# Gathers paced by TensorE's block count, and half of the one-hot work moved to ScalarE

## The chip, the core and the metric

The kernel runs on one core of one Trainium2 chip. The time is the device time of one launch in microseconds (us); lower is better. A core has five engines that run their own instruction streams side by side and meet only at semaphores: TensorE (PE, matmuls, with its weight loads shown as PEld), VectorE (DVE), ScalarE (ACT), GpSimd (POOL) and SyncE (SP), and 16 DMA engines that serve the queues of SP and of POOL.

## The reference, cut to what matters

One decoder layer on 256 tokens of width 1024, with attention first and then PEER, a retrieval over 16384 experts of one neuron each. The change lies in PEER:

```
q = (h @ wq).reshape(T, 8, 2, 128)
s1, s2 = scores of both halves against 128 sub-keys each
v1, i1 = top_k(s1, 16); v2, i2 = top_k(s2, 16)
sc, ci = top_k(v1[..., :, None] + v2[..., None, :] (256 sums), 16)
e = i1[ci // 16] * 128 + i2[ci % 16]
g = softmax(sc)
act = gelu(einsum('td,thkd->thk', h, exp_u[e]))
w = g * act
out = einsum('thk,thkd->td', w, exp_v[e])
```

So each token picks 8 x 16 = 128 experts out of 16384, and the layer then adds the gated result (gate2(c), a 1024 x 1024 product with a vector) and ends with an RMSNorm.

## The kernel before

**Two ways for two sets of tokens.** For 176 tokens (MANY) every expert is computed. The first product has 128 blocks (BLOCKS); block n multiplies one 512 KB piece of `peer_u` (`raw<-in_u_t`) with the tokens, 8 matmuls of 128x176 in `u_block` (each is recorded as two), and ScalarE's gelu of the result goes to `act[:, n, :]`. Then `act` is multiplied by a gate that is zero for unchosen experts. The second product has 128 blocks too; `v_block` multiplies a 512 KB piece of `peer_v` (`raw<-in_v_b`) with `act[:, n, :]`. For the other 80 tokens the 128 chosen rows of each are gathered: 80 indirect transfers of 512 KB from `u_rows` and 80 from `v_rows` (tiles `rows`, 10 slots, gather i into `slot_of(i)`). VectorE takes a dot product of each gathered u tile (`dot`) and adds each gathered v tile, weighted, to a sum (`weigh_rows`).

**The transfers.** SP streams the 256 blocks in order through 5 buffers (`raw`): load n waits until TensorE has used block n-5 (`block_used`). From v block 63 (G2_LOAD) on it puts one of the 8 pieces of the second gate's weights (`g2_w`, 512 KB each) behind each v block. POOL issues the gathers; gather i waits only until VectorE has finished with the tile that was in its slot (`rows_used`).

**The gating period.** After u block 56 (GATE_AT), every third block TensorE builds the gates of 8 tokens (`gates(g)`, 22 groups, 16 matmuls of 128x128): one-hot rows of the first key (`oh1`) times one-hot rows of the second key scaled with the gate value. The gate value is split in a high part and a low part in f16 (`part_h`), so `oh2g` has two halves, e = 0 and 1. VectorE makes `oh2`, `oh1` and both halves of `oh2g` in `onehots(g)`. In `gate_acts(g)` it multiplies the blocks that are there already; ScalarE copies the gates for later blocks in `keep_gates(g)`, and `late(n)` on VectorE applies them after gelu n. Between these, `some_dots` fits in two dots in each period of three blocks.

**Order.** Every stream is written out by hand; the constants at the file's head (GATE_AT, EVERY = 3, EARLY, G2_LOAD and so on) set at which block each piece of work stands.

**The end.** TensorE keeps the last 4 v blocks back (LAST), sums the few tokens with `few_sums`, finishes the 8 chunks one by one, and turns each back (`to_rows`); VectorE and ScalarE do the residual and the norm on three column pieces (PIECES).

Of the kernel before, what the change touches and what calls it, by code (L numbers as in the profile page):

```python
# [15 lines left out]
P = 128  # L16
# [28 lines left out]
EARLY = 12  # L45
# [7 lines left out]
EXP_AT = 46  # L53
SORT_SKIP = 2
TURN_AT = 52
GATE_AT = 56
# [7 lines left out]
G2_LOAD = 63  # L64
G2_SUM = 60
G2_ROW = 100
G2_GATE = 76
# [25 lines left out]
def hybrid_peer_layer(nc, x, c_col, c_row, rel_t, w_mod, w_gate, cols, b_row, lam, final_g,  # L93
                      w_in, w_out, wq, keys_t, u_t, u_rows, v_b, out):
    base = (nc.sbuf_base + 31) // 32 * 32
    with ExitStack() as ctx:
# [74 lines left out]
        idx = at("idx", R[4] + 2048, [P, TILES], U32)  # L171
        gate_few = at("gate_few", R[4] + 2128, [P, TILES])
# [31 lines left out]
        def sm(name, shape):  # L204
# [81 lines left out]
            sem, ("second_ready", "onehot_ready", "gates_ready", "gates_used", "gates_out"))  # L286
        lines_moved = sem("lines_moved")
# [108 lines left out]
        def _(sp):  # L396
# [59 lines left out]
            for n in range(STREAM):  # L456
                if n >= RAW:
                    sp.wait_ge(block_used, n - RAW + 1)
                sp.dma_start(raw[n % RAW][:, :], u_t[n] if n < BLOCKS else v_b[n - BLOCKS]
                             ).then_inc(raw_full[n % RAW], 16)  # L460
                if 0 <= n - BLOCKS - G2_LOAD < DC:

                    c = n - BLOCKS - G2_LOAD
                    sp.dma_start(g2_w[:, c, :], w_gate[1][:, c, :]).then_inc(shift_in[c], 16)
# [10 lines left out]
        def _(pool):  # L475
# [46 lines left out]
            for i in range(GATHERS):  # L522
# [8 lines left out]
                k = i % TILES  # L531
                nc.gpsimd.indirect_dma_start(out=rows[slot_of(i)][:, :], out_offset=None,  # L532
# [5 lines left out]
        def _(sc):  # L538
# [218 lines left out]

            for n in range(1, BLOCKS + 1):
# [5 lines left out]
                if group_at(n - 2 - GATE_AT) is not None:  # L764
                    keep_gates(group_at(n - 2 - GATE_AT))
                if n == EXP_AT:
                    for t in range(TT):
                        sc.wait_ge(gate_max, t + 1)
                        nc.scalar.activation(gate[:, 1 - t, :, :], gate[:, 1 - t, :, :], ACT.Exp).then_inc(gate_exp, 1)
# [25 lines left out]
        def _(pe):  # L795
# [383 lines left out]
            def gates(g):  # L1179

                pe.wait_ge(onehot_ready, g + 1)
                if g >= 2:
                    pe.wait_ge(gates_out, g - 1)
# [81 lines left out]
            for c in range(DC):  # L1265
# [7 lines left out]
                if c == DC - 2:  # L1273
                    pe.wait_ge(chunk_out, DC - 2)
                    few_sums(2)
# [5 lines left out]
        def _(ve):  # L1281
# [399 lines left out]
            def dot_in_sort():  # L1681

                places[0] += 1
                if places[0] > SORT_SKIP and dotted[0] < EARLY:
                    some_dots(1)
# [43 lines left out]
            def onehots(g):  # L1729

                if g >= 1:
                    ve.wait_ge(gates_ready, g)
                def rows(of):
# [40 lines left out]
            link(nc.vector.tensor_tensor(part_h[:, 1, :], chosenT[:, 2, :], part_h[:, 0, :], ALU.subtract))  # L1774
            onehots(0)
            some_dots(BEFORE_GATES)
            for n in range(GATE_AT + 1, BLOCKS + 2):
# [3 lines left out]
                if g is not None:  # L1781
# [3 lines left out]
                    else:  # L1785
                        some_dots(2)
                else:
                    some_dots(1)
# [8 lines left out]
            for i in range(TILES, GATHERS):  # L1797
# [12 lines left out]
            for k, cols in enumerate(PIECES):  # L1810
# [4 lines left out]
                nc.vector.tensor_tensor(xs[:, :, cols], xs[:, :, cols], peer[:, :, cols], ALU.add).then_inc(x2_ready, 1)  # L1815
                ve.wait_ge(x2_ready, k + 1)
                nc.vector.tensor_tensor(peer[:, :, cols], xs[:, :, cols], spread(final_gb[:, cols], 1, TT), ALU.mult
                                        ).then_inc(weighed, 1)
                if k == 1:
                    ve.wait_ge(squared, 1 + TT + 2 * TT)  # L1820
                    link(nc.vector.tensor_tensor(sq[:, 2, :], sq_cols[:, :, 0], sq_cols[:, :, 1], ALU.add))
                    nc.vector.tensor_scalar(sq[:, 2, :], sq[:, 2, :], EPS, None, ALU.add).then_inc(var_ready, 1)
# [60 lines left out]
```

## Time and profile before

| | |
|---|---|
| median of 3 runs | 897.26 us (895.4 to 900.44) |
| profiled execution | 894.99 us, of which the span of the trace is 893.2 us |
| PE busy | 854.6 us (96%), PEld 811.9 us (91%) |
| DVE busy | 552.8 us (62%) |
| ACT busy | 172.3 us (19%) |
| POOL busy | 191.7 us (21%) |
| HBM read | 275.50 MB, 310 GB/s over the span |
| first product's matmuls (L1175) | 311.0 us |
| second product's matmuls (L1204) | 326.5 us |

Each row of a timeline has its start and length in us from the span's start, then the engine, the line, the operation with its tiles (output <- input), the number of instructions, and in brackets how long the engine had been idle and who ended that. Rows of the view by windows have the stretch, its length, the busy time of the engine with its count of instructions, the granted TensorE clock (1.00 is 2.4 GHz, 0.50 is 1.2 GHz), the share of time in which the DMA engines were busy, and their rate in GB/s. A matmul's end is modelled, and a row's length holds some 0.16 us in which the next one already runs: TensorE's rows can look back to back while each starts a little late.

### The profile page before, as it was taken

The numbers are of one execution on the slowest core, as the hardware profiler recorded it, in microseconds if no ns is written. First come the engines' busy times: TensorE is split into PE (matmuls) and PEld (weight loads), VectorE is DVE, ScalarE is ACT, GpSimd is POOL, SyncE is SP. The second block draws the span as 40 slices with busy tenths as digits, with TensorE's granted clock in tenths as the row PEclk, the third lists the DMA queues.
The fourth block names the chain that finished last, engine by engine and source line by source line (L and its number), as shares of the span: only waits on it lengthen the run. The fifth ranks groups of instructions, "written<-read, shape, count | busy, mean of one in ns | idle before, by whom it ended". The sixth has DMA issues, their size and how long they took to land.

```text
span 893.2 us, 14368 instructions
## 1 busy us (share of the span) xinstructions
PE 854.6 (96%) x5750; PEld 811.9 (91%) x5750; DVE 552.8 (62%) x1114; ACT 172.3 (19%) x452; POOL 191.7 (21%) x200
## 2 busy tenths in 40 slices
PE   6999998999999999999999999999999669999996
PEld 4988888999999999999999999899999659999994
DVE  5959888638998986778777867554454574002004
ACT  4463576432111121111111110000000000000003
POOL 2000000000022136222333257333333341000000
PEclk9999999999999999999999999999999989999998
DMA  9998780605879979999999999999999999766761
GB/s 348 374 407 325 300 374 24 283 1 166 254 226 387 333 252 405 408 358 327 322 318 323 332 372 409 409 409 409 409 409 409 409 409 405 238 220 204 221 213 47
DMA packets 72612, 277.93 MB, mean 311 GB/s; under 512 B 8193, under 2 KB 10481, under 8 KB 71266
## 3 DMA queue, kind: packets, MB, share of 16 engines
q1 hardware_dynamic: 48626, 191.52, 57.7%
q0 software_dynamic: 23920, 85.49, 25.5%
q8 instruction: 46, 0.75, 0.3%
q14 instruction: 20, 0.16, 0.1%
HBM read 275.50 MB, written 1.48 MB: 310 GB/s over the span
## 4 chain that ended last, share of the span: by engine, by line
PE 86%; DMA 8%; DVE 4%; ACT 1%; issue 1%; another core or an unknown queue 0%; SPq 0%; ACTq 0%; DVEq 0%
PE banks L1175 33%; PE banks L1204 32%; DMA raw<-in_v_b 6%; PE banks L911 3%; PE banks L844 2%; PE banks L1187 2%; PE banks L864 2%; PE banks L907 1%; PE banks L849 1%; DMA raw<-in_u_t 1%; PE banks L980 1%; DVE sc_w L1327 1%; PE banks L820 1%; PE banks L1164 1%; PE banks L880 1%
## 5 line engine op out<-in xcount | busy, mean ns | idle before, releaser
L1204 PE MATMUL banks<-act,raw 128*128 128x176 f32 x2048 | 326.5, 320 | 16.0 <-DMA raw<-in_v_b 16.0
L1204 PEld LDWEIGHTS banks<-act,raw 128*128 128x128 f32 x2048 | 311.7, 193 | 30.5 <-DMA raw<-in_v_b 28.3
L1175 PE MATMUL banks<-hT,raw 128*128 128x176 f32 x2048 | 311.0, 313 | 1.4 <-DMA raw<-in_u_t 1.4
L1175 PEld LDWEIGHTS banks<-hT,raw 128*128 128x128 f32 x2048 | 305.5, 190 | 1.6 <-DMA raw<-in_u_t 1.6
L532 POOL DMA_INDIRECT rows<-in_u_rows,idx x80 | 96.4, 1205 | 158.7 <-DVE dots L1628 144.0
L1650 DVE SCALAR_TENSOR_TENSOR sum_pair<-rows,weight,sum_pair 128x1024 f32<-128x1024 f32 x63 | 80.9, 1284 | 78.9 <-DMA rows<-in_v_b,idx 78.8
L532 POOL DMA_INDIRECT rows<-in_v_b,idx x80 | 83.2, 1040 | 114.3 <-DVE sum_pair L1650 97.6
L1628 DVE CUSTOM_DVE_ANT_0 rows<-rows,h_pair 128x1024 f32<-128x1024 f32 x64 | 78.0, 1221 | 5.5 <-DMA rows<-in_u_rows,idx 5.2
L777 ACT ACTIVATE turned<-banks 128x176 f32<-128x176 f32 x8 | 2.5, 315 | 322.9 <-PE banks L1204 322.9
L737 ACT ACTIVATE act<-banks 128x176 f32<-128x176 f32 (+21 forms) x120 | 33.1, 276 | 117.8 <-PE banks L1175 113.6
L1761 DVE TENSOR_TENSOR act<-gelu_out,act 128x176 f32<-128x176 f32 (+21 forms) x71 | 18.4, 260 | 48.3 <-ACT act L737 43.0
L735 ACT ACTIVATE gelu_out<-banks 128x176 f32<-128x176 f32 (+21 forms) x71 | 18.0, 253 | 156.8 <-PE banks L1175 149.7
L498 POOL DMA_DIRECT2D h_lines<-h_stage x1 | 0.5, 531 | 210.0 <-ACT h_stage L762 210.0
L1814 DVE TENSOR_TENSOR peer<-banks,g2b 128x512 f32<-128x512 f32 (+1 forms) x3 | 2.6, 867 | 60.7 <-PE banks L1231 60.7
L1614 DVE TENSOR_TENSOR g2b<-banks,g2b 128x1024 f32<-128x1024 f32 x1 | 1.2, 1225 | 59.0 <-PE banks L813 59.0
L1743 DVE TENSOR_TENSOR oh2g<-oh,part_h 128x1024 f16<-128x1024 f16 x44 | 28.3, 685 | 0.0
L1187 PE MATMUL banks<-oh2g,oh 128*128 128x128 f16 x352 | 23.8, 218 | 0.5 <-DVE oh2g L1743 0.5
L1650 DVE SCALAR_TENSOR_TENSOR sum_spread<-rows,weight,sum_spread 128x1024 f32<-128x1024 f32 x15 | 19.2, 1283 | 6.9 <-DMA rows<-in_v_b,idx 6.3
L1187 PEld LDWEIGHTS banks<-oh2g,oh 128*128 128x128 f16 x352 | 21.9, 97 | 1.8 <-DVE oh2g L1743 0.7
L844 PE MATMUL banks<-h2r,high 128*128 128x512 f32 x96 | 22.9, 391 | 0.0
L911 PE MATMUL banks<-hT,win 128*128 128x256 f32 x88 | 22.2, 404 | 0.0
L1628 DVE CUSTOM_DVE_ANT_0 rows<-rows,h_spread 128x1024 f32<-128x1024 f32 x16 | 18.9, 1222 | 4.5 <-DMA rows<-in_u_rows,idx 4.5
(255 smaller groups left out, 883.7 us busy)
## 6 DMA issues: line engine op xcount, KB each, us to landing
raw<-in_u_t SPq DMA_DIRECT2D x128, 512.0 KB
raw<-in_v_b SPq DMA_DIRECT2D x128, 512.0 KB
wq<-in_wq SPq DMA_DIRECT2D x2, 4096.0 KB, 17.9
sh_w<-in_w_mod SPq DMA_DIRECT2D x8, 512.0 KB, 14.3
sc_w<-in_w_mod SPq DMA_DIRECT2D x8, 512.0 KB, 13.5
win<-in_w_in SPq DMA_DIRECT2D x8, 512.0 KB, 14.2
win<-in_w_in SPq DMA_DIRECT2D x1, 4096.0 KB, 20.8
sc_w<-in_w_mod SPq DMA_DIRECT2D x2, 2048.0 KB, 23.3
```

The costliest lines, as they stand in the source:

```text
L532: nc.gpsimd.indirect_dma_start(out=rows[slot_of(i)][:, :], out_offset=None, in_=u_rows if i < TILES else v_rows, in_offset=bass.IndirectOf ...
L735: last = nc.scalar.activation(gelu_out[:, n % 2, 0:before], bank[4 + n % 2][:, 0:before], ACT.Gelu)
L737: last = nc.scalar.activation(act[:, n, before:MANY], bank[4 + n % 2][:, before:MANY], ACT.Gelu)
L844: nc.tensor.matmul(both, high[:, c, e * P:(e + 1) * P], h2r[:, :, c, :], start=(c == 0), stop=False, skip_group_check=True)
L911: last = nc.tensor.matmul(out, full[name][:, c, col + e * P:col + (e + 1) * P], hT[:, c, :], start=(first and c == 0 and e == 0), stop=(c ...
L1175: last = nc.tensor.matmul(dst, raw[n % RAW][:, c * P:(c + 1) * P], hT[:, c, 0:MANY], start=(c == 0), stop=(c == DC - 1))
L1187: last = nc.tensor.matmul(out, oh1[:, k // PT, :, k % PT], oh2g[:, e, k // PT, :, k % PT], start=(e == 0), stop=(e == GP - 1))
L1204: return nc.tensor.matmul(chunk_place(c), raw[(BLOCKS + j) % RAW][:, c * P:(c + 1) * P], act[:, j, :], start=(j == 0 and c < 4), stop=(j = ...
L1628: nc.vector.tensor_tensor_reduce(out=tile, in0=tile, in1=h2_pair[:, :] if i < PAIRED else h2_spread[:, :], scale=1.0, scalar=0.0, op0=ALU. ...
L1650: ins = nc.vector.scalar_tensor_tensor(out=total[:, :], in0=tile, scalar=weight[:, k:k + 1], in1=total[:, :], op0=ALU.mult, op1=ALU.add)
L1743: last = nc.vector.tensor_tensor(oh2g[:, e, :, :, :], oh2[:, :, :, :], rows(part_h[:, e, :]), ALU.mult)
L1761: nc.vector.tensor_tensor(act[:, n, 0:before], gelu_out[:, n % 2, 0:before], act[:, n, 0:before], ALU.mult).then_inc(late_act, 1)
```

## The change

Four things move.

1. **Pacing.** From the eleventh v gather on (AHEAD = 10), POOL also waits for TensorE's block count: the gather of v tile k waits until v block int((k - 10) x 1.45) is about to start. The loads of `g2_w` start at v block 24 and come every 8 blocks, and VectorE's sum over them stands at every sixth weighed tile from tile 32 on. TensorE's two matmul pairs for it move from v block 100 to 108.
2. **The low half to ScalarE.** VectorE no longer makes `oh2g[:, 1]`. ScalarE makes it in `low_onehots(g, half)`, one ACTIVATE of 128x128 for each of the 8 tokens, scaled with a column of `part_low`, in two halves of four. TensorE's `gates(g)` waits for both (`low_ready`), besides `onehot_ready`.
3. **Dots.** One more dot stands in each gating period (three instead of two), and 13 instead of 12 in the sort (EARLY is 14, but there are 13 places); GATE_AT and TURN_AT and EXP_AT go up by one block.
4. **The end.** `few_sums(2)` stands one chunk later, and VectorE's sum of the first two pieces' squares moves behind the third piece's residual.

```
-EARLY = 12
+EARLY = 14
-EXP_AT = 46
+EXP_AT = 47
-TURN_AT = 52
-GATE_AT = 56
+TURN_AT = 53
+GATE_AT = 57
-G2_LOAD = 63
-G2_SUM = 60
-G2_ROW = 100
-G2_GATE = 76
+G2_LOAD = 24
+G2_SUM = 32
+G2_ROW = 108
+AHEAD = 10
+PACE = 1.45
...
+                since = n - BLOCKS - G2_LOAD
+                if 0 <= since < 8 * DC and since % 8 == 0:
+                    c = since // 8
                     sp.dma_start(g2_w[:, c, :], w_gate[1][:, c, :]).then_inc(shift_in[c], 16)
...
+                if i >= TILES + AHEAD:
+                    pool.wait_ge(block_used, BLOCKS + int((k - AHEAD) * PACE))
...
+            def low_onehots(g, half):
+                sc.wait_ge(second_ready, g + 1)
+                if g == 0 and half == 0:
+                    sc.wait_ge(cT_out, TT + 1)
+                if g >= 1 and half == 0:
+                    sc.wait_ge(gates_ready, g)
+                for k in range(half * GT // 2, (half + 1) * GT // 2):
+                    t = g * GT + k
+                    last = nc.scalar.activation(oh2g[:, 1, k // PT, :, k % PT], oh2[:, k // PT, :, k % PT], ACT.Copy,
+                                                scale=part_low[:, t:t + 1])
+                last.then_inc(low_ready, 1)
...
             for n in range(1, BLOCKS + 1):
                 gelu(n - 1)
...
                 if group_at(n - 2 - GATE_AT) is not None:
                     keep_gates(group_at(n - 2 - GATE_AT))
+                for half in range(2):
+                    g = group_at(n - half - 2 - GATE_AT + EVERY)
+                    if g is not None:
+                        low_onehots(g, half)
...
             def gates(g):
                 pe.wait_ge(onehot_ready, g + 1)
+                pe.wait_ge(low_ready, 2 * (g + 1))
...
-                if c == DC - 2:
+                if c == DC - 1:
                     pe.wait_ge(chunk_out, DC - 2)
                     few_sums(2)
...
                 ve.wait_ge(second_ready, g + 1)
-                for e in range(GP):
-                    last = nc.vector.tensor_tensor(oh2g[:, e, :, :, :], oh2[:, :, :, :], rows(part_h[:, e, :]), ALU.mult)
-                last.then_inc(onehot_ready, 1)
+                nc.vector.tensor_tensor(oh2g[:, 0, :, :, :], oh2[:, :, :, :], rows(part_h[:, 0, :]), ALU.mult
+                                        ).then_inc(onehot_ready, 1)
...
-                    some_dots(1)
+                    some_dots(2 if n % EVERY == GATE_AT % EVERY else 1)
...
-                if G2_SUM <= k < G2_SUM + DC:
-                    gate_sum(acc_g2, "g2", g2_w, range(k - G2_SUM, k - G2_SUM + 1))
-                if k == G2_GATE:
-                    second_gate()
+                if 0 <= k - G2_SUM < 6 * DC and (k - G2_SUM) % 6 == 0:
+                    c = (k - G2_SUM) // 6
+                    gate_sum(acc_g2, "g2", g2_w, range(c, c + 1))
+            second_gate()
```

**ScalarE, the first gating periods.** Before, from `keep_gates(0)` (L746) on: a gelu is the pair L735 (tokens that are gated already) and L737 (the rest), three gelus to a period.

```order
L746 ACTIVATE act<-banks 128x71x8 [waits lines_moved,gates_used]
L735 ACTIVATE gelu_out<-banks 128x8 [waits block_used]
L737 ACTIVATE act<-banks 128x168
L735 ACTIVATE gelu_out<-banks 128x8 [waits late_act,block_used]
L737 ACTIVATE act<-banks 128x168
L735 ACTIVATE gelu_out<-banks 128x16 [waits late_act,block_used]
L737 ACTIVATE act<-banks 128x160
L746 ACTIVATE act<-banks 128x68x8 [waits gates_used]
```

After, from `keep_gates(0)` (L752) on; the gelu pair is L741 and L743, and L773 is `low_onehots`, one row for the first instruction of a half and one for the other three.

```order
L752 ACTIVATE act<-banks 128x70x8 [waits lines_moved,gates_used]
L773 ACTIVATE oh2g<-oh_156,part_low 128x128 [waits gates_ready,second_ready]
L773 ACTIVATE oh2g<-oh_156,part_low 128x128 x3
L741 ACTIVATE gelu_out<-banks 128x8 [waits block_used]
L743 ACTIVATE act<-banks 128x168
L773 ACTIVATE oh2g<-oh_156,part_low 128x128 [waits second_ready]
L773 ACTIVATE oh2g<-oh_156,part_low 128x128 x3
L741 ACTIVATE gelu_out<-banks 128x8 [waits late_act,block_used]
L743 ACTIVATE act<-banks 128x168
```

The first half stands behind `keep_gates(0)`, that is behind the gelu of block 58. The second half stands behind one more gelu (the pair before it), that of block 59, which waits for `block_used` of that block.

**TensorE, the group of gates after block 59 of the change** (block 58 before). Before, L1175 is `u_block` and L1187 is `gates`:

```order
L1175 MATMUL banks<-hT,raw_130 128x176 [waits act_out,raw_full2]
L1175 MATMUL banks<-hT,raw_130 128x176 x7
L1175 MATMUL banks<-hT,raw_131 128x176 [waits act_out,raw_full3]
L1175 MATMUL banks<-hT,raw_131 128x176 x7
L1187 MATMUL banks<-oh2g,oh_158 128x128 [waits onehot_ready]
L1187 MATMUL banks<-oh2g,oh_158 128x128 x15
```

After, with L1198 and L1211 in their places:

```order
L1198 MATMUL banks<-hT,raw_131 128x176 [waits act_out,raw_full3]
L1198 MATMUL banks<-hT,raw_131 128x176 x7
L1198 MATMUL banks<-hT,raw_132 128x176 [waits act_out,raw_full4]
L1198 MATMUL banks<-hT,raw_132 128x176 x7
L1211 MATMUL banks<-oh2g,oh_159 128x128 [waits low_ready,onehot_ready]
L1211 MATMUL banks<-oh2g,oh_159 128x128 x15
```

The same stream, with the one more wait on ScalarE (`low_ready`) at the head of the 16 matmuls. The block just ahead of it is the one whose gelu stands in front of ScalarE's second half.

**SP, the second product.** Before, where the loads of `g_w` (the tile `g2_w`) begin:

```order
L459 DMA raw_128<-in_v_b 128x1024 [waits block_used]
L459 DMA raw_129<-in_v_b 128x1024 [waits block_used]
L464 DMA g_w<-in_w_gate 128x1024
L459 DMA raw_130<-in_v_b 128x1024 [waits block_used]
L464 DMA g_w<-in_w_gate 128x1024
L459 DMA raw_131<-in_v_b 128x1024 [waits block_used]
```

After:

```order
L462 DMA raw_130<-in_v_b 128x1024 [waits block_used]
L468 DMA g_w<-in_w_gate 128x1024
L462 DMA raw_131<-in_v_b 128x1024 [waits block_used]
L462 DMA raw_132<-in_v_b 128x1024 [waits block_used]
L462 DMA raw_128<-in_v_b 128x1024 [waits block_used]
L462 DMA raw_129<-in_v_b 128x1024 [waits block_used]
L462 DMA raw_130<-in_v_b 128x1024 [waits block_used]
L462 DMA raw_131<-in_v_b 128x1024 [waits block_used]
L462 DMA raw_132<-in_v_b 128x1024 [waits block_used]
L462 DMA raw_128<-in_v_b 128x1024 [waits block_used]
L468 DMA g_w<-in_w_gate 128x1024
```

A load of `g_w` stood behind each of 8 blocks in a row; now 8 blocks lie between two of them, and they begin 39 blocks sooner.

## Rows read from the trace of the kernel before

**Rows 1.** TensorE by windows (columns as told above), gating period and three stretches behind.

```profile
340.10:512.40 172.30, 171.85 (x1362) 1.00 0.95 348
533.90:698.10 164.20, 163.04 (x1026) 1.00 1.03 409
698.10:736.50 38.40, 23.57 (x113) 0.87 1.03 409
736.50:866.50 130.00, 129.99 (x853) 0.99 0.76 253
```

**Rows 2.** TensorE's timeline in the second product.

```profile
533.95 45.22 PE L1204 MATMUL banks<-act,raw 128*128 128x176 f32 x288
580.31 117.80 PE L1204 MATMUL banks<-act,raw 128*128 128x176 f32 x736 [1.14 <-DMA raw<-in_v_b]
700.68 2.65 PE L1204 MATMUL banks<-act,raw 128*128 128x176 f32 x16 [2.57 <-DMA raw<-in_v_b]
705.80 4.31 PE L1204 MATMUL banks<-act,raw 128*128 128x176 f32 x16 [2.47 <-DMA raw<-in_v_b]
736.51 73.55 PE L1204 MATMUL banks<-act,raw 128*128 128x176 f32 x480 [2.46 <-DMA raw<-in_v_b]
811.61 55.06 PE L1204 MATMUL banks<-act,raw 128*128 128x176 f32 x368
```

**Rows 3.** Line L459 (SP's block loads): who waited for it, us and times.

```profile
  PEld banks L1204: 28.3, 62
```

**Rows 4.** VectorE's timeline, one weighed v tile of some sixty.

```profile
588.93 1.28 DVE L1650 SCALAR_TENSOR_TENSOR sum_pair<-rows,weight,sum_pair 128x1024 f32<-128x1024 f32 x1 [1.28 <-DMA rows<-in_v_b,idx]
```

**Rows 5.** TensorE's timeline, one gating period, and a later group of gates.

```profile
382.33 7.37 PE L1175 MATMUL banks<-hT,raw 128*128 128x176 f32 x48
389.55 1.08 PE L1187 MATMUL banks<-oh2g,oh 128*128 128x128 f16 x16
...
503.37 1.08 PE L1187 MATMUL banks<-oh2g,oh 128*128 128x128 f16 x16
```

**Rows 6.** ScalarE's timeline, the same period.

```profile
387.36 0.21 ACT L735 ACTIVATE gelu_out<-banks 128x48 f32<-128x48 f32 x1 [2.01 <-PE banks L1175]
387.47 0.27 ACT L737 ACTIVATE act<-banks 128x128 f32<-128x128 f32 x1
387.62 0.55 ACT L746 ACTIVATE act<-banks 128x448 f32<-128x448 f32 x1
389.75 0.21 ACT L735 ACTIVATE gelu_out<-banks 128x48 f32<-128x48 f32 x1 [1.57 <-PE banks L1175]
```

**Rows 7.** ScalarE's timeline, operations with and without a scale read from a column.

```profile
9.83 2.56 ACT L560 ACTIVATE nat<-xs,rstd 128x512 f32<-128x512 f32 x4 [0.46 <-DVE rstd L1364]
37.78 0.61 ACT L645 ACTIVATE win1a_high<-win1a 128x512 fp32r<-128x512 f32 x1
38.30 0.55 ACT L636 ACTIVATE hT<-banks,a 128x256 f32<-128x256 f32 x1
```

**Rows 8.** Line L560: minimum, median, maximum in ns.

```profile
L560 ACT ACTIVATE nat<-xs,rstd x4: 706/706/722, 9.8 to 11.7; 128x512 f32<-128x512 f32 x4
```

**Rows 9.** Timeline of all engines, TensorE's weight load released by ScalarE.

```profile
883.62 0.32 ACT L777 ACTIVATE turned<-banks 128x176 f32<-128x176 f32 x1 [1.80 <-PE banks L1204]
...
883.99 0.14 PEld L1230 LDWEIGHTS banks<-ident,turned 128*128 128x128 f32 x1 [0.21 <-ACT turned L777]
```

**Rows 10.** VectorE's timeline, a late gating period.

```profile
501.66 1.28 DVE L1743 TENSOR_TENSOR oh2g<-oh,part_h 128x1024 f16<-128x1024 f16 x2
...
503.10 1.22 DVE L1628 CUSTOM_DVE_ANT_0 rows<-rows,h_pair 128x1024 f32<-128x1024 f32 x1
...
507.33 0.32 DVE L1761 TENSOR_TENSOR act<-gelu_out,act 128x160 f32<-128x160 f32 x1 [1.62 <-ACT act L737]
```

**Rows 11.** VectorE's timeline, the end.

```profile
884.76 0.16 DVE L1821 TENSOR_TENSOR sq<-sq_cols 128x2 f32<-128x2 f32 x1 [0.39 <-ACT end_junk L755]
...
885.04 0.68 DVE L1814 TENSOR_TENSOR peer<-banks,g2b 128x512 f32<-128x512 f32 x1
```

More of the change, by code:

```diff
@@ L171, in hybrid_peer_layer @@
         idx = at("idx", R[4] + 2048, [P, TILES], U32)
+        part_low = at("part_low", R[4] + 2816, [P, MANY])
         gate_few = at("gate_few", R[4] + 2128, [P, TILES])
@@ L286, in hybrid_peer_layer @@
             sem, ("second_ready", "onehot_ready", "gates_ready", "gates_used", "gates_out"))
+        low_ready = sem("low_ready")
         lines_moved = sem("lines_moved")
@@ L460, in _ @@
                              ).then_inc(raw_full[n % RAW], 16)
-                if 0 <= n - BLOCKS - G2_LOAD < DC:
-                    c = n - BLOCKS - G2_LOAD
+                since = n - BLOCKS - G2_LOAD
+                if 0 <= since < 8 * DC and since % 8 == 0:
+                    c = since // 8
                     sp.dma_start(g2_w[:, c, :], w_gate[1][:, c, :]).then_inc(shift_in[c], 16)
@@ L1684, in dot_in_sort @@
                 if places[0] > SORT_SKIP and dotted[0] < EARLY:
-                    some_dots(1)
+                    some_dots(min(1, EARLY - dotted[0]))
             for n, t in enumerate((1, 0)):
@@ L1732, in onehots @@
                     ve.wait_ge(gates_ready, g)
+                    ve.wait_ge(low_ready, 2 * g)
                 def rows(of):
@@ L1773, in _ @@
             link(nc.vector.tensor_copy(part_h[:, 0, :], chosenT[:, 2, :]))
-            link(nc.vector.tensor_tensor(part_h[:, 1, :], chosenT[:, 2, :], part_h[:, 0, :], ALU.subtract))
+            nc.vector.tensor_tensor(part_low[:, :], chosenT[:, 2, :], part_h[:, 0, :], ALU.subtract).then_inc(cT_out, 1)
             onehots(0)
@@ L1784, in _ @@
                         onehots(g + 1)
-                    else:
-                        some_dots(2)
+                elif n > GATE_AT + EVERY * NG:
+                    some_dots(2)
                 else:
-                    some_dots(1)
+                    some_dots(2 if n % EVERY == GATE_AT % EVERY else 1)
             some_dots(TILES)
@@ L1815, in _ @@
                 nc.vector.tensor_tensor(xs[:, :, cols], xs[:, :, cols], peer[:, :, cols], ALU.add).then_inc(x2_ready, 1)
+                if k == 2:
+                    ve.wait_ge(squared, 1 + TT + 2 * TT)
+                    link(nc.vector.tensor_tensor(sq[:, 2, :], sq_cols[:, :, 0], sq_cols[:, :, 1], ALU.add))
+                    nc.vector.tensor_scalar(sq[:, 2, :], sq[:, 2, :], EPS, None, ALU.add).then_inc(var_ready, 1)
                 ve.wait_ge(x2_ready, k + 1)
@@ L1818, in _ @@
                                         ).then_inc(weighed, 1)
[L1819 to L1822, printed above, removed]
             ve.wait_ge(rooted, 6)
```

## Prediction, made before the changed kernel was run

> **What bounds the kernel now.** I read the windows first, then TensorE's timeline, then who waits for whom. In the gating period TensorE is the bound: it is busy 171.85 of 172.30 us at full clock, with the DMA engines at 348 GB/s [rows 1]. One period is three blocks and a group of gates: 382.33 to 389.55 is 7.22 us, and the gates' 1.08 less the 0.16 that overlaps is 0.92, with no idle time noted [rows 5]. So whatever is added ahead of TensorE here is paid in full, and the slack of VectorE and ScalarE is worth nothing by itself.
>
> In the second product the bound is elsewhere. A block at full speed takes (55.06 - 0.16) / 23 = 2.39 us: these are the 23 blocks from 811.61 on, which end at 866.5 (16 records make a block) [rows 2]. But the first 64 blocks (x288 and x736) take 164.2 us, 2.57 each, although TensorE looks busy all the time: there the DMA engines stand at 409 GB/s [rows 1, 2]. The reader sees the reason in SP's line: TensorE's weight loads waited 62 times, 28.3 us, for a block's landing [rows 3], which the matmuls' row of one idle gap doesn't show. VectorE meanwhile takes a v tile every 1.28 + 1.28 us and waits half of that for the gather [rows 4]. A block and a gather in 2.56 us are 2 x 524,288 bytes, which is 409 GB/s: the two queues share the engines half and half, and a queue that has only its own half gets 2.56 us per transfer where TensorE wants one every 2.39. Then come the `g2_w` loads: seven blocks take from 698.1 to 736.51, 5.5 us each, since SP's half now holds a block and a `g2_w` piece by turns, and the clock is 0.87 on average [rows 1, 2]. Once the gathers are through, at about 740, the DMA engines have room and TensorE is the bound again (129.99 of 130.00 us, 253 GB/s) [rows 1].
>
> **What the pacing gives back.** From 533.95 to 866.50 are 332.55 us. At full speed it is 124 x 2.39 = 296.4, and the two pairs of matmuls for the gate 1.7 (809.9 to 811.61 [rows 2]): 298.1. The loss is 34.4: 64 x 0.17 = 11 beside the gathers, 38.4 - 7 x 2.39 = 21.7 with the `g2_w` loads, and some 1.7 in the slow block at 736.51 (the first of the 30 there).
>
> With the change, one block brings 1/1.45 = 0.69 gathers and, from block 24 to 80, an eighth of a `g2_w` piece. That is 1.69 x 0.524 MB in 2.39 us, 371 GB/s, and 1.815 x 0.524 / 2.39 = 398 GB/s with the pieces, both under 409. SP's share, 1.125 transfers or 247 GB/s, may exceed the half as POOL's 151 GB/s leaves 258. Five buffers give a load four blocks, 9.6 us, to land. So I take the full 34.4. The u gathers end earlier too: 17 dots before the first group and three in each period are 80 after 21 periods, at block 120, so the first ten v tiles lie ready and the last is asked for at block int(69 x 1.45) = 100. Its 80 weighings at 1.28 us [rows 4] fit in easily, with the gate at block 108. If the 97% is too tight, the bound is what the shares in the 64 blocks show: 0.17 us for each of blocks 24 to 80 and up to one transfer, 1.28 us at the full rate, for each of the 8 pieces: 9.5 + 10 = 20 us given back less.
>
> By the Trainium skill (DMA: Bandwidth & Descriptors, the opening table) a core gets some 358 GB/s of HBM. The rule speaks against this change: blocks 24 to 80 would take 0.952 / 358 = 2.66 us and the others up to 100 take 2.47, 19 us more. This trace disagrees: it reads 409 GB/s from HBM for 200 us [rows 1], and the measurement decides.
>
> **What the low half costs.** Here I expect most of the gain to go. Gates g stand behind block 56 + 3g, and the second half of their low one-hots stands on ScalarE behind the gelu of just that block. The gelu waits for the block's end. So TensorE, which is done with the block, waits for the gelu and four ACTIVATEs, 22 times, and everything behind it in its queue waits too. Before, only `onehot_ready` was waited for, and VectorE gave it in time: at 502.94 for gates at 503.37 [rows 5, 10]. The wait, step by step:
> - block's end to the gelu's start: 389.55 to 389.75, 0.20 us [rows 5, 6];
> - the gelu pair until the next may start: 387.36 to 387.62, 0.26 [rows 6];
> - four ACTIVATEs of 128x128 whose scale is read from a column. The trace has none of this width. With a column as scale, 512 wide, one takes 0.71 us [rows 8] and four take 2.56, so a further one costs 0.62 [rows 7]; without, 0.61 and 0.52 (37.78 to 38.30). The column costs 0.10. A column of output costs (0.55 - 0.27) / 320 = 0.87 ns [rows 6], so at 128 wide it is 0.71 - 0.33 = 0.38, the next 0.29 later: 3 x 0.29 + 0.38 = 1.25;
> - ScalarE's end to TensorE's load: 883.94 to 883.99, 0.05 [rows 9].
>
> The sum is 1.76, and with the first weight load uncovered 1.8: 22 x 1.8 = 39.6 us. The ends: with the plain 128-wide ACTIVATE, 0.27 and a pitch of 0.15 (387.47 to 387.62), four take 0.72, the wait is 1.23 and the sum 27; with the 512-wide row unscaled, four take 2.56 and the sum is 68. I take 1.8, near the lower end, because ScalarE's rows grow evenly with width.
>
> **The rest.** VectorE loses 0.60 (half of 1.28) and gains a dot of 1.15 in each period; in a late period it waits 1.62 us for ScalarE in front of `late` [rows 10], which hides the 0.55, and the high half is ready 0.6 us sooner than both halves were. Without the cover it would cost 22 x 0.55 = 12. ScalarE's first half lies in the 1.57 to 2.01 us in which it waits for TensorE [rows 6]. u stream and gathers need 6 transfers in a period, 7.7 us at 409 GB/s, against 8.1 (9.9 with the wait): at most nothing. The turn is one block later (2.39 us) for VectorE's one dot more (1.2) ahead of it: nothing. At the end VectorE starts its third piece at 885.04, behind small operations that waited for ScalarE from 884.37 on [rows 11]; without them it can start up to 0.67 sooner, but may then wait for TensorE, and the same operations follow later: I take 0.4 gained, between 0 and 0.7.
>
> **Sum.** 893.2 + 39.6 - 34.4 - 0.4 = 898.0, and 1.8 around the span: 899.8, against 894.99 for the profiled execution. That one lay 2.3 us below the median of 897.26; runs before the change differ by 5 us, probably in the stretch that the DMA bounds, which the change removes, so I don't add the 2.3. I predict 900.
>
> **Rivals.**
> - *The wait also lowers the clock* (15%, slower). The place is the block behind each gates group. For it: after a gap of 2.57 us a block still ran in 2.65 us, but after the next, of 2.47, one took 4.31 [rows 2], 1.7 us more, the 1.2 GHz level. Against it: the gap of 1.14 at 580.31 did nothing, the clock was 1.00 there [rows 1, 2]. If half of the 22 gaps of 1.8 us do it, 11 x 1.7 = 18: about 918. It decides from about three such blocks on.
> - *The ACTIVATEs are cheap* (12%): 1.23 us each time, 900 - 12 = 888. For it: the 0.15 pitch; against it: each row with a column as scale.
> - *The DMA still bounds the second product* (8%, slower): 20 us of the 34 stay away, about 918. For it: 97% use; against it: 409 GB/s held for 200 us, and gathers that slow down with the blocks.
> - *TensorE doesn't wait at the gates* (5%), because the second half is done in time: 900 - 40 = 860. Only the queue order speaks of it, and it says otherwise.
>
> **How the numbers follow.** My forecast has 60%, with its own range of 894 to 906 (the wait between 1.55 and 2.05 us). A measurement tells some 0.5% from no change, 4.5 us: same is 892.8 to 901.7. Of the 60, 20 are slower, 39 same, 1 faster; the clock's 15 and the DMA's 8 are slower: 43. The cheap ACTIVATEs are faster in 9 and same in 3, and the last case is faster in 5: faster 15, same 42. The range takes in half of the cheap case and most of the two slow ones: 887 to 918.
>
> **What would show it.** In the changed profile: gates (L1211) with idle time of about 1.8 us before them, ended by ScalarE's L773, 22 times, 40 us in sum; L773 at about 0.38 us; a period of 9.9 us. Behind it, 2.39 us per v block from the first to block 123, no `raw` waits in the second product, DMA at 370 to 400 GB/s until about block 100, and `g2_w` loads beside clock 1.00. I am wrong if the idle time ahead of the gates is short, if the clock in the gating period is under 1.00, or if v blocks take more than 2.45 us.

## The result, and the profile after

| | before | after |
|---|---|---|
| median | 897.54 us (895.4 to 900.77, 17 runs) | 902.8 us (900.75 to 905.46, 17 runs) |
| ratio | | 1.0058, 95% interval 1.0044 to 1.0071 |
| span of the profiled execution | 893.2 | 899.5 |
| first product begins | 203.32 | 202.62 |
| second product begins | 533.95 | 574.97 |
| sums of the few tokens begin (the end) | 866.50 | 873.20 |
| end of the span | 893.2 | 899.5 |

So the kernel is 0.6% slower, 5.3 us. The forecast was 900.0, in a range of 887 to 918. By stretch: +41.0 us up to the second product, -34.3 in it (332.55 to 298.23), -0.4 behind it, together +6.3. The prediction had +39.6, -34.4 and -0.4.

TensorE's timeline in the changed kernel, the first gates, two in the middle of the period, and the second product (L1198 is `u_block`, L1211 the gates, L1228 `v_block`):

```profile
343.69 1.08 PE L1211 MATMUL banks<-oh2g,oh 128*128 128x128 f16 x16 [1.70 <-ACT oh2g L773]
354.94 1.08 PE L1211 MATMUL banks<-oh2g,oh 128*128 128x128 f16 x16 [2.96 <-ACT oh2g L773]
...
374.94 1.08 PE L1211 MATMUL banks<-oh2g,oh 128*128 128x128 f16 x16 [1.71 <-issue]
375.86 7.38 PE L1198 MATMUL banks<-hT,raw 128*128 128x176 f32 x48
384.94 1.08 PE L1211 MATMUL banks<-oh2g,oh 128*128 128x128 f16 x16 [1.71 <-issue]
...
574.97 260.88 PE L1228 MATMUL banks<-act,raw 128*128 128x176 f32 x1744
835.68 1.88 PE L836 MATMUL banks<-acc_g,ones 128*128 128x512 f32 x4
```

Where [rows 5] has gates without idle time and 7.22 us of blocks between, 8.13 us to a period, each group but the second (2.96 us) now waits 1.71 us and the period is 10.00 us. And where [rows 2] has gaps of 1.14 to 2.57 us and a slow block, the second product now runs in one piece: 109 blocks (1744 / 16) in 260.88 us, 2.39 each.

The profile puts most of the gaps down to "issue", not to ScalarE; `gates` waits for several semaphores at once. ScalarE's own timeline shows who is late (L741 and L743 are the gelu pair, L752 is `keep_gates`):

```profile
381.14 0.58 ACT L752 ACTIVATE act<-banks 128x488 f32<-128x488 f32 x1
381.60 1.32 ACT L773 ACTIVATE oh2g<-oh,part_low 128x128 f16<-128x128 f16 x4
383.27 0.20 ACT L741 ACTIVATE gelu_out<-banks 128x32 f32<-128x32 f32 x1 [0.35 <-PE banks L1198]
383.36 0.28 ACT L743 ACTIVATE act<-banks 128x144 f32<-128x144 f32 x1
383.53 1.31 ACT L773 ACTIVATE oh2g<-oh,part_low 128x128 f16<-128x128 f16 x4
```

The first half (381.60) fits into time in which ScalarE would wait for TensorE anyway. The second stands behind the gelu, which starts at 383.27 when the block is done, and ends at 384.84; the gates start at 384.94.

The waits of TensorE on the gates, and two lines by group:

```profile
PE banks L1211 <- issue: 34.1, 20, 1.7
...
PE banks L1211 <- ACT oh2g L773: 4.7, 2, 3.0
```

```profile
L1211 PE MATMUL banks<-oh2g,oh 128*128 128x128 f16 x352 | 23.7, 218 | 38.8 <-issue 34.1
...
L773 ACT ACTIVATE oh2g<-oh,part_low 128x128 f16<-128x128 f16 x176 | 57.7, 438 | 0.0
```

22 waits sum to 38.8 us. Each also loses the 0.16 by which the records of work without a gap overlap, 3.5 together: 42.3. Take off the wait of 0.45 + 0.16 that the kernel before has once in this period, and the 0.7 by which the first product starts sooner: 41.0, the whole difference.

The windows of the changed kernel, TensorE (length, busy, granted clock, DMA share, GB/s), for [rows 1]:

```profile
342.00:550.00 208.00, 170.94 (x1324) 1.00 0.93 333
575.00:630.00 55.00, 55.00 (x370) 1.00 0.96 361
630.00:765.00 135.00, 134.88 (x904) 1.00 1.02 401
765.00:820.00 55.00, 55.00 (x370) 1.00 0.99 374
```

The clock stays at 1.00 in spite of 22 gaps, and in the second product the DMA engines carry 361 to 401 GB/s, while TensorE's weight loads wait 0.6 us in all for a block's landing.

### The profile page after: what moved, and what is told of

Its sections match the earlier page's. It is cut to its first block, busy times and chain, and to the rows that moved or that the text cites. A ratio compares the mean times of both kernels' runs of the same rounds, so it can differ in the third digit from the quotient of the medians.

```text
span 899.5 us, 14634 instructions
## 1 busy us (share of the span) xinstructions
PE 838.6 (93%) x5750; PEld 804.8 (89%) x5750; DVE 541.4 (60%) x1091; ACT 224.3 (25%) x628; POOL 194.2 (22%) x200
## 4 chain that ended last, share of the span: by engine, by line
PE 87%; issue 4%; DVE 3%; DMA 3%; ACT 1%; another core or an unknown queue 0%; ACTq 0%; SPq 0%; DVEq 0%
PE banks L1228 33%; PE banks L1198 33%; PE banks L934 3%; PE banks L1211 3%; PE banks L867 2%; PE banks L887 1%; PE banks L930 1%; PE banks L872 1%; DMA raw<-in_u_t 1%; PE banks L1003 1%; DMA raw<-in_v_b 1%; DVE sc_w L1351 1%; PE banks L843 1%; PE banks L1187 1%; PE banks L903 1%
## 5 line engine op out<-in xcount | busy, mean ns | idle before, releaser
L1198 PE MATMUL banks<-hT,raw 128*128 128x176 f32 x2048 | 311.0, 313 | 1.4 <-DMA raw<-in_u_t 1.4
L1228 PE MATMUL banks<-act,raw 128*128 128x176 f32 x2048 | 308.0, 313 | 0.1
L1228 PEld LDWEIGHTS banks<-act,raw 128*128 128x128 f32 x2048 | 305.7, 190 | 2.2 <-issue 1.0
L1198 PEld LDWEIGHTS banks<-hT,raw 128*128 128x128 f32 x2048 | 305.5, 190 | 1.6 <-DMA raw<-in_u_t 1.6
L538 POOL DMA_INDIRECT rows<-in_v_b,idx x80 | 89.6, 1120 | 199.4 <-PE banks L1228 132.2
L538 POOL DMA_INDIRECT rows<-in_u_rows,idx x80 | 91.5, 1144 | 158.4 <-DVE dots L1652 144.3
L743 ACT ACTIVATE act<-banks 128x176 f32<-128x176 f32 (+21 forms) x121 | 33.4, 276 | 120.4 <-PE banks L1198 118.3
L1211 PEld LDWEIGHTS banks<-oh2g,oh 128*128 128x128 f16 x352 | 20.5, 97 | 44.0 <-issue 44.0
L1211 PE MATMUL banks<-oh2g,oh 128*128 128x128 f16 x352 | 23.7, 218 | 38.8 <-issue 34.1
L773 ACT ACTIVATE oh2g<-oh,part_low 128x128 f16<-128x128 f16 x176 | 57.7, 438 | 0.0
L741 ACT ACTIVATE gelu_out<-banks 128x176 f32<-128x176 f32 (+21 forms) x70 | 17.6, 251 | 143.9 <-PE banks L1198 134.0
L1777 DVE TENSOR_TENSOR act<-banks,act 128x464 f32<-128x464 f32 (+21 forms) x22 | 19.7, 897 | 3.3 <-ACT act L743 3.3
L867 PEld LDWEIGHTS banks<-h2r,high 128*128 128x128 f32 x96 | 17.6, 188 | 3.4
## 6 DMA issues: line engine op xcount, KB each, us to landing
sh_w<-in_w_mod SPq DMA_DIRECT2D x8, 512.0 KB, 14.2
win<-in_w_in SPq DMA_DIRECT2D x8, 512.0 KB, 14.2
```

The source lines that it names most:

```text
L743: last = nc.scalar.activation(act[:, n, before:MANY], bank[4 + n % 2][:, before:MANY], ACT.Gelu)
L773: last = nc.scalar.activation(oh2g[:, 1, k // PT, :, k % PT], oh2[:, k // PT, :, k % PT], ACT.Copy, scale=part_low[:, t:t + 1])
L867: nc.tensor.matmul(both, high[:, c, e * P:(e + 1) * P], h2r[:, :, c, :], start=(c == 0), stop=False, skip_group_check=True)
L1198: last = nc.tensor.matmul(dst, raw[n % RAW][:, c * P:(c + 1) * P], hT[:, c, 0:MANY], start=(c == 0), stop=(c == DC - 1))
L1211: last = nc.tensor.matmul(out, oh1[:, k // PT, :, k % PT], oh2g[:, e, k // PT, :, k % PT], start=(e == 0), stop=(e == GP - 1))
L1228: return nc.tensor.matmul(chunk_place(c), raw[(BLOCKS + j) % RAW][:, c * P:(c + 1) * P], act[:, j, :], start=(j == 0 and c < 4), stop=(j = ...
```

## The experiments

Ratios are to the kernel before, run on the same chip. Differences between experiments are those of the medians as measured; taken from the ratios they come out up to 2 us apart.

**1. VectorE makes both halves again, the rest of the change stays.**

```
-                    low_onehots(g, half)
...
-                pe.wait_ge(low_ready, 2 * (g + 1))
...
-                nc.vector.tensor_tensor(oh2g[:, 0, ...], ...).then_inc(onehot_ready, 1)
+                for e in range(GP):
+                    last = nc.vector.tensor_tensor(oh2g[:, e, ...], oh2[...], rows(part_h[:, e, :]), ALU.mult)
+                last.then_inc(onehot_ready, 1)
```

> The changed kernel with one part undone: VectorE makes both halves of the one-hots again and TensorE waits for VectorE alone; pacing, third dot and end stay. Theory A (the wait for ScalarE's second half costs 41 us and nothing else of the change slows the first product): the period falls from 10.00 to 8.13 us, no idle time before the gates, about 861 us (902.8 - 41.5), the second product unchanged at 298 us. Rival B (at 8.13 us a period the three block loads and three gathers, 7.7 us at 409 GB/s, no longer fit beside each other, or VectorE with 3 dots and both halves, some 7.6 us a period, comes too late): block waits or idle time before the gates of 0.5 to 1 us a period, 875 to 885 us.

Measured: 860.99 us (858.72 to 862.04), ratio 0.958 (0.9555 to 0.9604). Its gates and second product on TensorE:

```profile
385.33 1.08 PE L1206 MATMUL banks<-oh2g,oh 128*128 128x128 f16 x16
386.25 7.37 PE L1194 MATMUL banks<-hT,raw 128*128 128x176 f32 x48
393.46 1.08 PE L1206 MATMUL banks<-oh2g,oh 128*128 128x128 f16 x16
...
535.47 260.61 PE L1223 MATMUL banks<-act,raw 128*128 128x176 f32 x1744
```

The period is back at 8.13 us with three dots in it, and the second product starts 39.5 us sooner (535.47 for 574.97). Only the second period is longer, 10.16 us, by the stall near 350 us that the next experiment shows too. VectorE had the room: the low half on ScalarE saved nothing that was needed, and cost 42 us of time by the medians (902.8 to 861.0), 39.5 between the two profiled executions. Rival B is refuted: no block waited in these periods.

**2. Only the low half, on the kernel before** (no pacing, two dots).

```
+                for half in range(2):
+                    g = group_at(n - half - 2 - GATE_AT + EVERY)
+                    if g is not None:
+                        low_onehots(g, half)
...
+                pe.wait_ge(low_ready, 2 * (g + 1))
```

> The kernel before with only the low half moved to ScalarE: two dots in a period, unpaced gathers, gate loads at block 63. Theory A: 1.87 us in front of each of the 22 groups of gates, 897.5 + 41 = 938.5 us, the second product as before at 332 us. Rival C (the wait is set by VectorE's third dot or by the DMA, not by ScalarE's place in the order): the period stays under 9 us and the time under 915 us.

Measured: 942.5 us (941.3 to 942.95), ratio 1.0497 (1.0477 to 1.0517). Its waits:

```profile
PE banks L1207 <- issue: 35.8, 21, 1.7
```

The second product starts at 578.93, 45.0 later than before, and takes 333.85 us, 1.3 longer than before. So the loss doesn't need the rest of the change, and no slack further on takes it back. The waits with their overlap are 37.6 + 22 x 0.16 = 41.1. The other 4 us lie in one place, the second period, which takes 14.2 us for 10.0:

```profile
350.48 4.25 PE L1194 MATMUL banks<-hT,raw 128*128 128x176 f32 x16 [0.73 <-ACT act L739]
356.49 1.08 PE L1207 MATMUL banks<-oh2g,oh 128*128 128x128 f16 x16 [1.75 <-ACT oh2g L769]
```

There TensorE stands still three times within its blocks, the last time for a gelu, and then a block runs slow (granted clock 0.59); it is the stall near 350 us that comes back below.

**3. Only the pacing and the spread `g2_w` loads, on the kernel before** (two dots per period).

```
+                if 0 <= since < 8 * DC and since % 8 == 0:
...
+                if i >= TILES + AHEAD:
+                    pool.wait_ge(block_used, BLOCKS + int((k - AHEAD) * PACE))
```

> The kernel before with only the pacing: gathers from the eleventh v tile on wait for the block count, the gate loads start at v block 24 and come every 8 blocks; dots, gates and end as before. Theory A: the second product falls from 332.5 to some 300 us, 897.5 - 33 = 864.5 us; with two dots a period some 20 u gathers are left for its first blocks, so 1 to 3 us less is given back than in the changed kernel. Rival D (the pacing needs the third dot: the leftover u gathers push everything behind them): only 20 us come back, about 877 us.

Measured: 879.07 us (876.15 to 880.42), ratio 0.9787 (0.9757 to 0.9817). The main theory gave 864.5 and is wrong by 15; the time is that of rival D (877). Its timeline on TensorE, and one window:

```profile
581.09 18.02 PE L1209 MATMUL banks<-act,raw 128*128 128x176 f32 x112 [1.00 <-DMA raw<-in_v_b]
601.58 20.68 PE L1209 MATMUL banks<-act,raw 128*128 128x176 f32 x128 [2.47 <-DMA raw<-in_v_b]
624.96 20.59 PE L1209 MATMUL banks<-act,raw 128*128 128x176 f32 x128 [2.71 <-DMA raw<-in_v_b]
648.00 164.10 PE L1209 MATMUL banks<-act,raw 128*128 128x176 f32 x1088 [2.45 <-DMA raw<-in_v_b]
...
534.00:648.00 114.00, 105.11 (x659) 1.00 1.03 409
```

Without the third dot u gathers reach into the second product (POOL issues the last at 540.61), and the v gathers behind them are late against the pace: a count that has long been reached holds nothing back. From 564 to about 600 us POOL issues a gather about every 2.56 us. Then the block count does hold it, but the gathers issued before still stand in its queue: from 605 to 653 us POOL issues 11 and VectorE takes 19 tiles, still one every 2.56 us.

```profile
612.79 0.94 POOL L537 DMA_INDIRECT rows<-in_v_b,idx  x1 [4.18 <-PE banks L1209]
623.03 0.94 POOL L537 DMA_INDIRECT rows<-in_v_b,idx  x1 [4.18 <-PE banks L1209]
...
645.23 1.28 DVE L1655 SCALAR_TENSOR_TENSOR sum_pair<-rows,weight,sum_pair 128x1024 f32<-128x1024 f32 x1 [1.26 <-DMA rows<-in_v_b,idx]
```

So the DMA engines stay at 409 GB/s up to 648, and from 601.58 on every eighth block meets a `g2_w` piece and a gap; behind 648 the blocks take 2.41. The second product takes 315.4 us (534.02 to 849.45): pacing and spread give back 17.1 us without the dot, but they take hold 114 us into it.

**4. One ACTIVATE instead of four in the second half** (the low halves of three of eight tokens are left at zero; one memset is added).

```
-                for k in range(half * GT // 2, (half + 1) * GT // 2):
+                for k in range(GT - 1 if half else 0, (half + 1) * GT // 2):
```

> The changed kernel with three of the four ACTIVATEs left out of ScalarE's second half of each group (the low halves of three tokens of eight stay zero, so that part of the gates is left out). Theory A: each ACTIVATE left out takes 0.29 us off the wait; it falls from 1.87 to about 1.0 us, 22 x 0.87 = 19 us, about 884 us. Rival E (the wait is a fixed delay of the hand-over between the engines, the number of ACTIVATEs counts little): above 895 us.

Measured: 884.52 us (884.07 to 885.1), ratio 0.9852 (0.9833 to 0.987). The gates wait 17.6 us in 21 times, 0.84 each for 1.71: three ACTIVATEs less are 0.87, 0.29 each. The wait isn't a fixed delay of the hand-over (rival E).

```profile
PE banks L1211 <- issue: 17.6, 21, 0.8
```

**5. The scale without a column** (the constant 1.0 in place of `part_low`; the scaling is left out).

```
-                                                scale=part_low[:, t:t + 1])
+                                                scale=1.0)
```

> The changed kernel with the constant 1.0 as scale of ScalarE's low one-hots instead of a column of part_low (the scaling with the low part is left out). It prices the column. Prediction's rows: a plain ACTIVATE of this width 0.27 us, pitch 0.15, with float32; with the column I took pitch 0.29. Theory A: the pitch falls to 0.15 to 0.19 and the last one to 0.27 to 0.34, four take 0.72 to 0.91, the wait at L1211 falls from 1.71 to 1.1 to 1.3 and the kernel to 890 to 894 us. Rival L (the column costs nothing at this width; the strided f16 output does): no change, 902 us, L773 at 0.44.

Measured: 894.63 us (892.62 to 899.6), ratio 0.9968 (0.9945 to 0.9991).

The ACTIVATEs as a group (busy us, mean ns | idle before):

```profile
L773 ACT ACTIVATE oh2g<-oh 128x128 f16<-128x128 f16 x176 | 41.7, 351 | 0.0
```

The second half on ScalarE, and the gates on TensorE:

```profile
383.05 0.94 ACT L773 ACTIVATE oh2g<-oh 128x128 f16<-128x128 f16 x4
```

```profile
384.09 1.08 PE L1211 MATMUL banks<-oh2g,oh 128*128 128x128 f16 x16 [1.34 <-issue]
```

438 against 351 ns: the column costs 0.09 us in each ACTIVATE, as the prediction read it from wider rows (0.10). Four of them save 0.37 at the gates, and 22 x 0.37 = 8.1 us is the measured gain. What the prediction had low is the rest: 0.35 us for this form without the column, where I went by the 0.27 to 0.28 of float32 gelu rows. For the same reason the bounds of theory A are all missed by a little (0.20 apart for 0.15 to 0.19, 0.35 for 0.27 to 0.34, the wait 1.34 for 1.1 to 1.3, 894.6 us for 890 to 894). The Trainium skill (ScalarE: Activation LUTs, the section "What ACT_TABLE_LOAD costs", where it gives ACTIVATE's measured time) has 93 ns for such a column operand and 93 ns of overlap between neighbours. This case agrees on the first and not on the second: of 0.44 us with the column the next starts 0.29 later, of 0.35 without it 0.20 later, an overlap of 0.15 both times.

**6. Both halves in the place of the first**, ahead of the last gelu.

```
-                    g = group_at(n - half - 2 - GATE_AT + EVERY)
+                    g = group_at(n - 2 - GATE_AT + EVERY)
```

> The changed kernel, but both halves of ScalarE's low one-hots stand in the place of the first half, behind keep_gates and ahead of the gelu of the last block before the gates. In the changed kernel's trace the first half starts 1.6 us ahead of the time at which the gates could start (381.60 for 383.23). Eight ACTIVATEs are 7 x 0.29 + 0.44 = 2.5 us, so TensorE waits 2.5 - 1.6 + 0.05 = 0.9 to 1.0 us, not 1.87: 22 x 0.9 = 19 to 20 us under the changed kernel, 883 us. L1211 idle 0.8 us each. The late gelu costs nothing. Rival K (the delayed gelu of the last block holds the next u block or VectorE's late up as much): 900 us, no gain.

Measured: 882.75 us (882.46 to 884.48), ratio 0.9812 (0.9766 to 0.9858).

ScalarE's eight ACTIVATEs and the gelu behind them, and the gates on TensorE:

```profile
379.46 2.48 ACT L773 ACTIVATE oh2g<-oh,part_low 128x128 f16<-128x128 f16 x8
381.80 0.18 ACT L741 ACTIVATE gelu_out<-banks 128x32 f32<-128x32 f32 x1
```

```profile
382.03 1.08 PE L1211 MATMUL banks<-oh2g,oh 128*128 128x128 f16 x16 [0.95 <-issue]
```

```profile
PE banks L1211 <- issue: 16.5, 21, 1.0
```

Same instructions, another place in ScalarE's queue: the wait is 0.95 here and 0.79 in the mean instead of 1.71, and 20 us are back. The gelu that now starts late holds TensorE once, for 0.5 us, near the stall at 350 us. So half of the loss is the place behind a gelu that waits for the block, and the other half is plain work: eight ACTIVATEs are 2.48 us from the point where `oh2` is there and ScalarE is free.

**7. ScalarE makes the first half only**, VectorE the low half of the other four tokens.

```
+                nc.vector.tensor_tensor(oh2g[:, 1, GQ // 2:GQ, :, :], oh2[:, GQ // 2:GQ, :, :],
+                                        rows(part_h[:, 1, :])[:, GQ // 2:GQ, :, :], ALU.mult).then_inc(onehot_ready, 1)
```

> The changed kernel, but ScalarE makes only the first half of the low one-hots (4 of 8 tokens, behind keep_gates, before the last gelu ahead of the gates) and VectorE the low half of the other 4 tokens. Theory A (the loss is the wait for the second half behind the last gelu): no L1211 wait, a period of 8.13 us, 861 us, like the kernel with all on VectorE; VectorE's 0.3 us less per period is slack and worth nothing. Rival F (any wait of TensorE on ScalarE's low half costs, also for the first half): one that ends at 1.0 us or more per period, 883 us. Rival G (VectorE's time still sets something in the period): 3 to 6 us under 861.

Measured: 861.7 us (860.89 to 864.17), ratio 0.9581 (0.9534 to 0.9628), a period of 8.13 us, without idle time before the gates:

```profile
384.12 1.08 PE L1209 MATMUL banks<-oh2g,oh 128*128 128x128 f16 x16
...
392.25 1.08 PE L1209 MATMUL banks<-oh2g,oh 128*128 128x128 f16 x16
```

Four ACTIVATEs on ScalarE that end ahead of the gelu cost nothing, and the 0.3 us that VectorE is spared bring nothing. It beats both kernels, as experiment 1 does (0.958), and can't be told from it.

**8 to 10. Third dot, pacing and spread taken apart**, all with both halves on VectorE. Experiment 8 has neither pacing nor spread, and keeps the rest of points 3 and 4 of the change:

```
-G2_LOAD = 24
+G2_LOAD = 63
...
-                if 0 <= since < 8 * DC and since % 8 == 0:
+                if 0 <= since < DC:
...
-                if i >= TILES + AHEAD:
-                    pool.wait_ge(block_used, BLOCKS + int((k - AHEAD) * PACE))
```

> VectorE makes both halves of the one-hots; the third dot per period and the end stay as in the change; the gathers are not paced and the g2_w loads stand at v blocks 63 to 70 as before. Model of the second product (A): two queues share half and half, one transfer each in 2.56 us, for as long as gathers run. Before, from 534 to 740: 80.5 transfers of SP, 8 of them g2_w, leave 72 blocks, 206 - 72 x 2.39 = 34 lost, as measured. With the third dot 10 v tiles lie ready and 70 are left: 179 us, 70 SP transfers of which 3.5 to 4 g2_w: 66.5 blocks, 179 - 159 = 20 lost, 18 to 19 by the same scale: 879.5 us. Rival H (the dot alone brings the whole gain since u gathers no longer reach over): 861. Rival I (the dot brings nothing in the second product): 895.

Experiment 9 takes the pacing away and leaves the spread (VectorE's sum over piece c at tile 36 + 8c):

> As the last, but the g2_w loads are spread over v blocks 24 to 80 as in the change (VectorE's sum over piece c at tile 36 + 8c, at the last tile at the latest); the gathers are still not paced. Model A: in the 179 us of gathers SP has 70 transfers, 6 of them g2_w: 64 blocks, 179 - 153 = 26 lost, 24.5 by the same scale: 885 us, so spreading the loads without pacing makes it 5 worse, and pacing is worth 24. Rival J (the spread loads alone are what gives the 22 us of the g2_w stretch back): 872 or less.

Experiment 10 leaves the pacing and has the `g2_w` loads in a row:

> VectorE makes both halves, third dot, gathers paced as in the change; but the g2_w loads stand behind v blocks 63 to 70 in a row as before. It fills the table: neither 881, spread alone 890, both 861. Model A: in the eight blocks SP moves two transfers per block and POOL 0.69, together 2.69 x 0.524 MB = 3.45 us at 409 GB/s for 2.39: 8.5 us late, of which up to four blocks' head start in the buffers hide what they had in reserve: 864 to 870 us. Rival M (SP's half rules: a block takes 5 us there as before): 20 lost, 881. Rival N (the buffers hide all of it): 861, the spread is worth nothing beside the pace.

| third dot, and | time | ratio, 95% interval | raw waits in the second product |
|---|---|---|---|
| neither (8) | 881.28 (879.53 to 882.6) | 0.9794 (0.9749 to 0.984) | 8.3 us, 7 times |
| spread alone (9) | 890.19 (888.73 to 891.64) | 0.9894 (0.9848 to 0.994) | 15.4 us, 8 times |
| pacing alone (10) | 870.04 (869.07 to 871.19) | 0.9667 (0.9635 to 0.97) | 6.4 us, 6 times |
| both (1) | 860.99 | 0.958 | none |

Second product of experiment 8, windows on TensorE:

```profile
582.00:706.00 124.00, 123.93 (x782) 1.00 1.03 409
706.00:723.00 17.00, 11.21 (x68) 1.00 1.03 410
```

and of experiment 9, with a row of its timeline:

```profile
600.00:715.00 115.00, 103.80 (x640) 0.97 1.03 409
...
716.27 106.96 PE L1221 MATMUL banks<-act,raw 128*128 128x176 f32 x704 [2.38 <-DMA raw<-in_v_b]
```

The picture that fits all four: as long as gathers run unheld, the two queues have one transfer each in 2.56 us, so the loss is that stretch less the blocks in it at 2.39. It gave 20 us for experiment 8 (measured 317.8 - 298.1 = 19.7 in the second product) and 26 for experiment 9, where 30.2 were lost. There the gathers run until about 718, 186 us and not 179, and the time came out 5 us above the expected 885. TensorE does 65 blocks up to 716.27, and six `g2_w` pieces come beside them (SP issues the seventh at 725.77): 71 transfers in 184.0 us, 2.59 each, and 184.0 - 65 x 2.39 = 28.7 us lost. Spreading the loads is 9 us worse than leaving them in a row as long as the gathers are unheld, and 8 to 9 better once they are paced. In experiment 10 the stretch with the pieces in a row holds the loss. Its six blocks from 692.69 to 714.53 take 3.64 us each, near the 3.45 that 2.69 transfers take, and the second product is 9.4 us longer than in experiment 1, so the buffers hid next to nothing:

```profile
692.69 6.72 PE L1224 MATMUL banks<-act,raw 128*128 128x176 f32 x32 [1.93 <-DMA raw<-in_v_b]
700.46 2.65 PE L1224 MATMUL banks<-act,raw 128*128 128x176 f32 x16 [1.04 <-DMA raw<-in_v_b]
```

## Why the prediction was right, point by point

- **The bound in the gating period is TensorE**, and what is put ahead of it is paid in full: right. Experiment 2 pays 45 us for the low half alone, experiment 1 gets 39.5 back.
- **The wait, 1.8 us, 22 times, 39.6:** it is 1.87, and the second product begins 41.0 later. Term by term: to the gelu 0.20 (383.07, where the gates could start, to 383.27), as said; the gelu pair 0.26, as said; the four ACTIVATEs 1.31, not 1.25, since the last takes 0.44, not 0.38; the hand-over 0.10, not 0.05. Experiments 4 and 5 price the third term apart: 0.29 for each further ACTIVATE, 0.09 of it for the column. The second group waited 2.96, 1.25 more, which no step had: two of ScalarE's gelus there start 1.7 and 1.2 us later behind TensorE's blocks than in the period at 375.86, the first of them (351.28, after 2.62 us of idle time) released by something the profile calls remote. The kernel before has it at the same place (353.40, idle 4.09), with 0.45 at the gates; in experiment 1 it cost 2 us and in experiment 2 4 us; what it is stays open.
- **The second product gives back 34.4:** 34.3, but the prediction puts it all under the pacing. Experiments 1 and 8 show which parts do it: the third dot, which takes the u gathers out of the second product, 14.7 (332.55 to 317.8), pacing and spread together the other 19.7. The prediction named the dot's role in a sentence (80 dots at block 120) but gave it no price, and in experiment 3, without the dot, the second product keeps 315.4 us: half of the gain is missing. Pacing and spread give back 17.1 there, so the two parts nearly add up (14.7 + 17.1 = 31.8 of 34.3). The main expectation of experiment 3 left the dot's part out.
- **Three dots and the one-hots are covered by ScalarE's waits and DMA has room for the u gathers:** right, and even without the low half moved (experiment 1: 8.13 us at 402 GB/s).
- **The end, -0.4:** -0.4. VectorE's third piece starts 18.2 us behind the start of the few tokens' sums, for 18.5 before, and now waits for TensorE, one of the two things named.

The end's line, for [rows 11]:

```profile
891.39 0.69 DVE L1838 TENSOR_TENSOR peer<-banks,g2b 128x512 f32<-128x512 f32 x1 [1.12 <-PE banks L1255]
```

- **The rivals:** the clock in the gating period stayed at 1.00, so the first one is refuted at this length of gap; the ACTIVATEs weren't cheap (0.29 apart, not 0.15); the DMA didn't bound the second product (0.6 us of waits on `raw` there); and the wait at the gates was there 22 times. Of the 2.8 us by which the median lies above the forecast, 1.4 are the wait at the gates. The rest is how the executions lie: the profiled one took 901.34 us, 1.5 under the median of all, as the one of before lay 2.3 under its own. The prediction left that out, because it took the spread between runs for something that the change removes; it did not (4.7 us between the fastest and the slowest run after, 5.4 before).

## What to carry to other kernels

Before moving work to an idle engine, look at what stands in front of it in that engine's queue: if that is an instruction that waits for the very engine to be relieved, the whole work lands on the critical path however idle the engine is in the sum (here 42 us for work that was free where it was, and free again when half of it was put ahead of the gelu). When two queues share saturated DMA engines, the one whose data is needed late should be held to the pace of the consumer. The hold shows only once that queue is ahead of the pace and what it issued before has landed (in experiment 3 after 114 us), and spreading further loads into a stretch that is still saturated makes it worse (9 us here). Two changes that were made together can hide each other: the useful one here was worth 4%, and with the other it came out as 0.6% slower.

## What the runs showed of the hardware that I had not expected

- The DMA engines carried 402 GB/s over 172 us of the gating period and 398 over 100 us of the second product (experiment 1), and TensorE idled for no block there. The prediction weighed a limit of some 358 GB/s of the Trainium skill (DMA: Bandwidth & Descriptors); another page of the Trainium skill (HBM Reference, section Specifications (TRN2)) says that a core that streams alone gets well above that share. This trace agrees with that.

```profile
340.00:512.00 172.00, 170.70 (x1341) 1.00 1.02 402
600.00:700.00 100.00, 100.00 (x672) 1.00 1.01 398
```

- The clock doesn't follow from the length of a gap alone. 22 gaps of 1.7 to 3.0 us, one every 10 us, left it at 1.00. In experiment 2, where blocks ran beside gathers and `g2_w` pieces by turns, each gap of 2.46 us was followed by a block in 4.33 us with a mean granted clock of 0.60, that is mostly at the 1.2 GHz level, and each gap of 0.79 by one in 2.65 at 1.00 (the last line is the window of one of the slow blocks):

```profile
752.24 2.65 PE L1224 MATMUL banks<-act,raw 128*128 128x176 f32 x16 [0.79 <-DMA raw<-in_v_b]
757.36 4.33 PE L1224 MATMUL banks<-act,raw 128*128 128x176 f32 x16 [2.46 <-DMA raw<-in_v_b]
762.48 2.65 PE L1224 MATMUL banks<-act,raw 128*128 128x176 f32 x16 [0.79 <-DMA raw<-in_v_b]
...
757.40:761.70 4.30, 4.29 (x16) 0.60 1.03 411
```

  In experiment 10 a gap of 1.93 was followed by two blocks in 6.72 us instead of 4.94, with a mean clock of 0.96 in this window:

```profile
680.00:720.00 40.00, 33.57 (x205) 0.96 1.01 402
```

  And the longer gap isn't the one that costs: in experiment 3 a gap of 2.71 us, at 624.96, left the clock at 1.00, and in experiment 9 one of 1.95, at 647.23, was followed by a clock of 0.63 over 3.7 us. What else it depends on, the runs don't settle.
- An f16 ACTIVATE of 128 columns into a strided tile takes 0.07 us more than a float32 one of 144 columns (0.35 to 0.28). The float32 one also reads the matmuls' banks and not a tile. Which of stride, type and source costs it wasn't tried.
